# Group norm by chunk with w_out split by k, and the router's chain in another order

## What was changed

Two changes in one kernel. First, the group norm is done for each chunk of 128 tokens. The centring is one product with `cen` (identity minus the mean's matrix), the squares are spread over their head by a product with `blk`, and the inverse root is Exp(-0.5 Ln(v)). ln_g, ln_b and g are folded into `gT` and `bonus` ahead of it. The first chunk's norm lies inside the second chunk's recurrence. `w_out` takes the attention's half of k (4 to 7) first and the group norm's half (0 to 3) behind it. Second, the second norm takes its inverse root by Ln and Exp too; the router's Exp waits for the negated maximum alone; the gather of the first pass comes ahead of the bias products of `b_down`; the pass counts, the expert row and the weighted selection come behind the first selection, and two memsets ahead of x2.

```diff
@@ -235,6 +235,8 @@
         x_inv = [view(work_f, 3072, [8, HD]), view(ws, 15104, [8, HD])]
         xt_inv = [view(work_f, 3584, [8, HD]), view(ws, 15616, [8, HD])]
         w2 = view(work_f, 4608, [8, HD])
+        gn_sq = [view(ws, 6912 + 1024 * c, [RT, P]) for c in range(2)]
+        gn_y = [view(ws, 7424 + 1024 * c, [RT, P]) for c in range(2)]
         prow = view(ws, 0, [P])
         prow2 = view(ws, 128, [P])
...
@@ -846,6 +848,22 @@
                         mm(B(6)[p0:p0 + HD, m * HD:(m + 1) * HD], kitok[:, h * HD:(h + 1) * HD],
                            vtok[:, 0, h * HD:(h + 1) * HD], start=m == 0, stop=False, skip_group_check=True)
 
+            def group_centre(c, bank):
+
+                pe.wait_ge(S("yo_copied"), c + 1)
+                if c == 0:
+                    pe.wait_ge(*at("cen_ready"))
+                mm(B(bank), cen[:, :], yT[:, 0:RT, c * P:(c + 1) * P], start=True, stop=True)\
+                    .then_inc(S("gn_centred"), 1)
+
+            def group_spread(c, bank):
+
+                pe.wait_ge(S("gn_squared"), c + 1)
+                if c == 0:
+                    pe.wait_ge(S("gn_scaled"), 1)
+                mm(B(bank), blk[:, :], gn_sq[c].rearrange("p m t -> p (m t)"), start=True, stop=True)\
+                    .then_inc(S("gn_spread"), 1)
+
             for c in range(TT):
                 if c == 0:
                     pe.wait_ge(S("ktr_ready"), 4)
@@ -861,9 +879,10 @@
                 if c == 0:
                     for c_ in range(TT):
                         pe.wait_ge(S(f"xt_ready{c_}"), 6)
+                else:
+                    group_centre(0, 6)
+                    pe.wait_ge(S("ada_summed"), 5)
                 ada_product(4 + c, 7)
-                if c:
-                    pe.wait_ge(S("yo_copied"), 1)
                 pe.wait_ge(S("rr_a"), c + 1)
                 pe.wait_ge(S("rr_d"), c + 1)
                 for q in range(8):
@@ -871,6 +890,8 @@
                         last = mm(B(0)[a0:a0 + HD, q * HD:(q + 1) * HD], xt_inv[c][a0:a0 + HD, q, :],
                                   rr[a0:a0 + HD, q, :], start=True, stop=True)
                 last.then_inc(S("w_done"), 1)
+                if c:
+                    group_spread(0, 6)
                 wkv_out(c)
                 ada_turn(4 + c, 7)
                 pe.wait_ge(S("w_copied"), 2 * c + 1)
@@ -895,43 +916,37 @@
                               start=False, stop=m == RT - 1, skip_group_check=True)
                 last.then_inc(S("yo_done"), 1)
 
-            yrf = yT[:, 0:RT, :].rearrange("p m t -> p (m t)")
-            pe.wait_ge(S("yo_copied"), 2)
-            for j in range(2):
-                last = mm(B(j), blk[:, :], yrf[:, 512 * j:512 * (j + 1)], start=True, stop=True)
-            last.then_inc(*mark("gn_mean"))
+            def w_out_part(n, half, ks):
+
+                for jj in range(2):
+                    j = 2 * half + jj
+                    for k in ks:
+                        last = mm(bank2(4 + 2 * (n - 18) + half)[:, jj, :], slot8(pro_slot(n))[:, k, j * P:(j + 1) * P],
+                                  yT[:, k, :], start=k == 4 and jj == 0, stop=k == 3, skip_group_check=True)
+                return last
+
+            group_centre(1, 0)
             pe.wait_ge(S("ada_summed"), 6)
             ada_product(6, 7)
-            ada_product(7, 6)
-            pe.wait_ge(*at("gn_sq"))
-            gsq = work_f[:, 0:1024]
-            for j in range(2):
-                last = mm(B(2 + j), blk[:, :], gsq[:, 512 * j:512 * (j + 1)], start=True, stop=True)
-            last.then_inc(*mark("gn_var"))
+            group_spread(1, 5)
+            ada_product(7, 2)
             ada_turn(6, 7)
-            ada_turn(7, 6)
-            pe.wait_ge(S("ada_summed"), 7)
-            ada_product(8, 7)
-            pe.wait_ge(S("ada_summed"), 8)
-            ada_product(9, 6)
-            ada_turn(8, 7)
-            ada_turn(9, 6)
-
-
+            ada_turn(7, 2)
+            ada_product(8, 1)
+            ada_product(9, 3)
+            ada_turn(8, 1)
+            ada_turn(9, 3)
+            arrived(18)
+            w_out_part(18, 0, range(4, KT))
             pe.wait_ge(*at("y_ready"))
-            for n in (18, 19):
-                arrived(n)
-                if n == 19:
+            w_out_part(18, 0, range(4)).then_inc(S("halves_used"), 1)
+            for half in range(1, 4):
+                n = 18 + half // 2
+                if half == 2:
+                    arrived(19)
                     pe.wait_ge(S("ada_summed"), 10)
-                w = slot8(pro_slot(n))
-                for half in range(2):
-                    b = 4 + 2 * (n - 18) + half
-                    for jj in range(2):
-                        j = 2 * half + jj
-                        for k in range(KT):
-                            last = mm(bank2(b)[:, jj, :], w[:, k, j * P:(j + 1) * P], yT[:, k, :],
-                                      start=k == 0, stop=k == KT - 1)
-                    last.then_inc(S("halves_used"), 1)
+                w_out_part(n, half % 2, range(4, KT))
+                w_out_part(n, half % 2, range(4)).then_inc(S("halves_used"), 1)
 
             pe.wait_ge(*at("x2sq"))
             for k in range(KT):
...
@@ -965,19 +980,8 @@
             last.then_inc(*mark("ranks"))
             pe.wait_ge(*at("wt_ready"))
             for i in range(TT):
-                last = tr(B(0)[0:E_N, i * P:(i + 1) * P], wt[:, i, :])
+                last = tr(B(1)[0:E_N, i * P:(i + 1) * P], wt[:, i, :])
             last.then_inc(*mark("wt_turned"))
-
-            pe.wait_ge(*at("wtT_ready"))
-            pe.wait_ge(S("h2tok_a"), 2)
-            pe.wait_ge(S("h2tok_d"), 2)
-            pe.wait_ge(S("b_down_in"), 16)
-            for m in range(KT):
-                mm(bank2(4 + m // 2)[:, m % 2, :], b_down[:, m * P:(m + 1) * P], gt[0:E_N, 0:T],
-                   start=m % 2 == 0, stop=False, skip_group_check=True)
-
-            pe.wait_ge(S("bgu_in"), 16 * 4)
-
 
             def gather(g):
 
@@ -1005,8 +1009,20 @@
                                   skip_group_check=True)
                 return last
 
+            def down_bias(ms):
+                for m in ms:
+                    mm(bank2(4 + m // 2)[:, m % 2, :], b_down[:, m * P:(m + 1) * P], gt[0:E_N, 0:T],
+                       start=m % 2 == 0, stop=False, skip_group_check=True)
+
+            pe.wait_ge(S("h2tok_a"), 2)
+            pe.wait_ge(S("h2tok_d"), 2)
             gather(1)
+            pe.wait_ge(*at("wtT_ready"))
+            pe.wait_ge(S("b_down_in"), 16)
+            down_bias(range(2))
             turn_x(1)
+            down_bias(range(2, KT))
+            pe.wait_ge(S("bgu_in"), 16 * 4)
             pe.wait_ge(*at("npass_ready"))
             pg = pe.alloc_register("pe_pg")
             pe.reg_mov(pg, 0)
...
@@ -1497,57 +1513,60 @@
                     if l > 1:
                         ac.wait_ge(S(f"xp{c}"), l - 1)
                     A(y_inv[c], q8(B(lv[c][0])), ACT.Copy).then_inc(S(f"y_copied{c}"), 1)
+            def group_square(c, bank):
+                ac.wait_ge(S("gn_centred"), c + 1)
+                A(gn_sq[c], q8(B(bank), RT), ACT.Square).then_inc(S("gn_squared"), 1)
+
+            def group_root(c, bank):
+                ac.wait_ge(S("gn_spread"), c + 1)
+                ch.link(A(gn_sq[c], q8(B(bank), RT), ACT.Ln, bias=small[:, 1:2], scale=1.0 / HD))
+                A(gn_sq[c], gn_sq[c], ACT.Exp, scale=-0.5).then_inc(S("gn_root"), 1)
+
             for c in range(TT):
                 ac.wait_ge(S("r_done"), c + 1)
                 A(rr[:, 0:4, :], q8(B(2)[:, 0:T], 4), ACT.Copy).then_inc(S("rr_a"), 1)
+                if c:
+                    group_square(0, 6)
                 ada_copy(4 + c, 7)
                 ac.wait_ge(S("w_done"), 3 * c + 1)
                 A(uu, q8(B(0)), ACT.Copy).then_inc(S("w_copied"), 1)
+                if c:
+                    group_root(0, 6)
                 ac.wait_ge(S("w_done"), 3 * c + 2)
                 A(w2[HD:P, :, :], q8(B(1)[HD:P, :]), ACT.Copy).then_inc(S("w_copied"), 1)
                 ac.wait_ge(S("yo_done"), c + 1)
                 A(yT[:, 0:RT, c * P:(c + 1) * P], q8(B(4), RT), ACT.Copy).then_inc(S("yo_copied"), 1)
 
-            gsq = view(work_f, 0, [RT, T])
-            gmean = view(work_f, 1024, [RT, T])
-            ac.wait_ge(*at("gn_mean"))
-            for j in range(2):
-                last = A(gmean[:, 2 * j:2 * j + 2, :], bank2(j), ACT.Copy, scale=1.0 / HD)
-            last.then_inc(*mark("gn_meanc"))
-            ac.wait_ge(*at("gn_cent"))
-            A(gsq, yT[:, 0:RT, :], ACT.Square).then_inc(*mark("gn_sq"))
+            group_square(1, 0)
             ada_copy(6, 7)
-            ada_copy(7, 6)
-            ac.wait_ge(*at("gn_var"))
-            for j in range(2):
-                last = A(gmean[:, 2 * j:2 * j + 2, :], bank2(2 + j), ACT.Sqrt, bias=small[:, 1:2], scale=1.0 / HD)
-            last.then_inc(*mark("gn_rs"))
-            ada_copy(8, 7)
```

(154 more changed lines are left out.)

## What the kernel has to compute

```python
    # rwkv7_time_mix, after the recurrence; y is (B, S, 8 heads, 64)
    mean = jnp.mean(y, axis=-1, keepdims=True)
    var = jnp.mean(jnp.square(y - mean), axis=-1, keepdims=True)
    y = ((y - mean) * lax.rsqrt(var + RWKV_LN_EPS)).reshape(B, S, W) * ln_g + ln_b
    bonus = jnp.sum(r_h * k_h * r_k, axis=-1, keepdims=True) * v_h
    y = (y + bonus.reshape(B, S, W)) * g
...
    # hybrid_layer
    mods = jax.nn.silu(c) @ w_ada + b_ada
    x = x + gate1 * (jnp.concatenate([y_rwkv, y_moba], axis=-1) @ w_out)
    h = rms_norm(x, norm2_g) * (1.0 + scale2) + shift2
    y = moe_ffn(h.reshape(B * S, D), ...)
    return x + gate2 * y
...
    # moe_ffn
    logits = (h @ w_router + b_router).astype(jnp.float32)
    top_val, top_idx = lax.top_k(logits, TOP_K)
    weights = jax.nn.softmax(top_val, axis=-1)
    ...
        gu = xb @ w_gate_up[e] + b_gate_up[e]
        gate = jnp.minimum(gu[:, :D_FF], SWIGLU_LIMIT)
        up = jnp.clip(gu[:, D_FF:], -SWIGLU_LIMIT, SWIGLU_LIMIT)
        act = (up + 1.0) * gate * jax.nn.sigmoid(SWIGLU_ALPHA * gate)
        return act @ w_down[e] + b_down[e]
```

## Baseline

| | |
|---|---|
| median of 3 runs | 1650.49 us (1647.32 to 1656.59) |
| the profiled execution: time, span | 1648.1 us, 1646.4 us |
| busy share of the span: PE, DVE, ACT, DMA queue q1 | 93%, 21%, 18%, 73.8% |
| 265 to 288 us, group norm: PE busy, DVE busy, granted clock, DMA share | 14.95 us, 13.07 us, 0.80, 0.71 |
| 288 to 319 us, `w_out`: PE busy, granted clock, DMA share | 30.28 us, 0.92, 1.02 |
| 319 to 334 us, second norm: PE busy, granted clock | 8.53 us, 1.00 |
| 334 to 347 us, router's logits and turns: PE busy, granted clock | 12.79 us, 0.50 |
| 450 to 900 us, expert loop: PE busy, granted clock, DMA share and rate | 431.24 us, 1.00, 1.01, 428 GB/s |
| idle of TensorE ahead of the loop's gate and up products | 43.9 us, ended by DMA into the ring |

### Profiler output for the unedited kernel

The page is one execution under the profiler, slowest core; times in us unless marked ns, Lnnn a source line. Parts: engine busy times, 40 slices in busy tenths (PEclk is TensorE's granted clock), DMA queues, the critical chain, the costliest instruction groups (busy, mean ns, idle before and its releaser), DMA issues.

```text
span 1646.4 us, 20399 instructions
## 1 busy us (share of the span) xinstructions
PE 1538.4 (93%) x8422; PEld 791.8 (48%) x8423; DVE 347.3 (21%) x665; ACT 288.6 (18%) x451; POOL 36.7 (2%) x86
## 2 busy tenths in 40 slices
PE   5999897969999999999999999999999999999998
PEld 3885783743333333333333333333333785788543
DVE  2243433141212111212112121111211232310002
ACT  2223312021112121111111111111111232100000
POOL 5000110000000000000000000000000000000000
PEclk9999997959999999999999999999999999999999
DMA  9632115928999999999999999999999922444420
GB/s 354 245 114 102 53 53 196 376 103 347 428 426 430 428 429 427 430 429 428 429 429 428 428 430 429 428 429 429 428 428 429 341 103 103 154 153 154 153 102 25
DMA packets 75037, 503.22 MB, mean 306 GB/s; under 512 B 5278, under 2 KB 8496, under 8 KB 50416
## 3 DMA queue, kind: packets, MB, share of 16 engines
q1 hardware_dynamic: 72240, 498.22, 73.8%
q10 hardware_dynamic: 2752, 4.34, 0.8%
HBM read 501.49 MB, written 1.05 MB: 305 GB/s over the span
## 4 chain that ended last, share of the span: by engine, by line
PE 70%; DMA 24%; DVE 3%; ACT 2%; ACTq 1%; issue 1%; SPq 0%; DVEq 0%
DMA ring<-in_w_gate_up 23%; PE psum L1039 16%; PE psum L1075 9%; PE psum L1285 6%; PE psum L1300 5%; PE psum L598 5%; PE psum L1107 3%; PE psum L1003 3%; PE psum L531 3%; PE psum L987 2%; PE psum L932 2%; PE psum L1242 2%; PE psum L1310 2%; PE psum L1032 1%; PE psum L645 1%; PE psum L1257 1%
## 5 line engine op out<-in xcount | busy, mean ns | idle before, releaser
L1039 PE MATMUL psum<-ring,work 128*64 128x512 f32 x2048 | 458.1, 598 | 43.9 <-DMA ring<-in_w_gate_up 43.9
L1039 PEld LDWEIGHTS psum<-ring,work 128*64 128x64 f32 x2048 | 140.7, 137 | 359.8 <-issue 270.3
L1075 PE MATMUL psum<-ring,work 128*64 128x512 f32 x1024 | 226.8, 595 | 1.6
L2021 DVE TENSOR_SCALAR work<-psum 128x512 f32<-128x512 f32 x32 | 22.1, 692 | 637.4 <-PE psum L1039 637.4
L1075 PEld LDWEIGHTS psum<-ring,work 128*64 128x64 f32 x1024 | 71.5, 137 | 136.3 <-issue 129.9
L1569 ACT ACTIVATE work<-work 128x512 f32<-128x512 f32 x32 | 20.1, 629 | 441.4 <-DVE work L2021 441.4
L1285 PE MATMUL psum<-xT,ring 128*128 128x256 f32 x448 | 96.9, 379 | 0.0
L1285 PEld LDWEIGHTS psum<-xT,ring 128*128 128x128 f32 x448 | 85.0, 190 | 11.5
L1300 PE MATMUL psum<-ring 128*128 128x512 f32 x192 | 82.6, 592 | 0.0
L598 PE MATMUL psum<-hT,ring 128*128 128x256 f32 (+1 forms) x368 | 80.4, 380 | 1.1 <-DMA ring<-in_w_in 1.1
L598 PEld LDWEIGHTS psum<-hT,ring 128*128 128x128 f32 (+1 forms) x368 | 68.3, 186 | 13.3 <-ACT hT L1375 1.3
(11 more groups left out here) (420 smaller groups left out, 1275.3 us busy)
## 6 DMA issues: line engine op xcount, KB each, us to landing
ring<-in_w_gate_up SPq DMA_DIRECT2D x128, 2048.0 KB, 32.0
ring<-in_w_down SPq DMA_DIRECT2D x72, 2048.0 KB, 35.3
ring<-in_w_ada SPq DMA_DIRECT2D x12, 2048.0 KB, 10.0
ring<-in_w_up SPq DMA_DIRECT2D x8, 2048.0 KB, 7.6
ring<-in_w_in SPq DMA_DIRECT2D x6, 2048.0 KB, 14.1
ring<-in_w_out SPq DMA_DIRECT2D x4, 2048.0 KB, 8.1
ring<-in_w_in_sb SPq DMA_DIRECT2D x4, 2048.0 KB, 22.8
ring<-in_w_mem_kv SPq DMA_DIRECT2D x1, 2048.0 KB, 8.9
```

Source lines behind the costliest of these rows:

```text
L1039: ins = mm(B(1 + u)[CAP * h:CAP * (h + 1), :], xe[:, k % 4, k // 4, :], w[:, k % 2, c0:c0 + 512], start=False, stop=k == KT - 1)
L1075: last = mm(B(3)[CAP * h:CAP * (h + 1), :], act[:, k % 4, k // 4, :], w[:, k % 4, 512 * h:512 * (h + 1)], start=k == 0, stop=k == KT - 1)
```

## Forecast, written ahead of the run

One serial chain through TensorE, VectorE and ScalarE ahead of the weight-stream-bound expert loop sets the pace. Terms 6.5 + 2 + 1.2 + 7.5 = 17 us, all ahead of the loop, give 1634 us, range 1627 to 1642.

## On the chip

Run time went down by 1.3%.

The changed kernel takes 1630.52 us (median of 4 runs, 1623.04 to 1633.52) against 1653.26 us for the kernel before (4 runs, 1647.32 to 1656.59): ratio 0.9873, 95% interval 0.9845 to 0.9901. The profiled execution took 1627.95 us, its span 1626.2 us, 20.2 us less than before; the mean granted clock rose from 0.976 to 0.982.

The account below looks back on a forecast made before the run.

Parts of the forecast that it names:

- The full ring: Before the loop: DMA engines nearly idle, ring full, so a loop starting x us sooner should end x us sooner.
- Group norm: Ahead of w_out: first chunk's norm inside the second chunk's recurrence; w_out starts at about 281.5, 6.5 us sooner.
- The split by k: In w_out: taking k in two halves should hide a wait of little size.
- Clock at w_out: At w_out: TensorE no longer comes from an idle gap at half clock, another 2 us.
- Second norm: Norm behind w_out: the 1.75 us reciprocal becomes an Exp of 0.5 us, saving 1.2 us.
- Router: Logits to loop: gather starts about 350 instead of 362.5, six of eight bias products follow; about 7.5 us sooner.
- The slower side: In w_out: TensorE's clock stays at its lower level, costing some 27 us, ending at 1661 us; slower 0.02.

## Afterwards

### Why the prediction held, and where its terms were off

The forecast was 1634 us, 16.5 us under 1650.49, within 1627 to 1642; measured were 1630.52 us and a fall of 22.7 us in the medians, 20.2 us in the profiled spans.

**The cause.** The chain ahead of the expert loop became 19.1 us shorter, and the loop, bound by its weight stream, ended as much sooner. In eight kernels whose loops began anywhere from 352.0 to 371.1 us, the time from the first gate and up product to the end was 1273.3 to 1275.5 us. Two parts of nearly equal weight made the chain shorter, and they add within the spread of the runs: the group norm's part alone took 1641.26 us (9.1 less than the kernel before it), the router's with the second norm's root alone 1638.38 us (12.0 less), both at once 19.9 us less than that same kernel.

**How the terms met.** The forecast added 6.5 us for the group norm, 2 for the clock, 1.2 for the second norm and 7.5 for the router. The trace has 6.5, 0.8, 0.5 and 11.0 us, and 0.2 us in the logits. That the sum came within 2 us of the 19.1 us is in part luck: the clock and the second norm were put 1.9 us too high, the router 3.5 us too low.

**The full ring.** That the ring is full and waiting, so that a sooner loop ends as much sooner, was right. With the first six expert loads held back by 12.6 us, beyond their place in the kernel before, the kernel took 1628.95 us, no more than with them early: the earlier issue of the loads was no part of the gain.

**Group norm, 6.5 us.** The size was right (w_out starts 6.47 us sooner). The forecast explained it above all by the first chunk's norm running inside the second chunk's recurrence; what was taken away is mostly VectorE's reciprocal of 6.55 us. With the norm left whole behind the recurrence, w_out unsplit, and only Sqrt and reciprocal replaced by Ln and Exp (1.06 us for the Exp), the stretch from the end of the recurrence to w_out fell from 23.26 to 17.77 us. That kernel took 1630.41 us in the median, but of runs from 1622.50 to 1636.51 us. The chunks shorten the stretch to 14.91 us, 2.86 us more, and make the second chunk's recurrence longer by about 1.5 us (18.55 instead of 17.07), with two new products of 2.07 and 1.13 us in it. The split by k was to hide a small wait; in the changed kernel it hides none, since y is complete at 277.67 us and TensorE reaches w_out at 281.70, held by the ada products. In the kernel with the whole norm and the new root TensorE waited 1.82 us there.

**Clock at w_out, 2 us.** Half of this step failed. w_out did run at the upper level throughout (granted 1.00, 27.79 us instead of 30.28, so 2.49 us less). TensorE came to it straight from the ada products; before, it had stood idle for 7.53 us, and w_out began at the lower level (granted 0.50 from 288.17 to 292 us). But the sum of squares behind it then ran in part at half clock, 5.41 us instead of 3.72, so 0.8 us remained. So it is in all eight kernels: in the five with the norm by chunk w_out took 27.79 and the sum of squares 5.41 us; in the three with the whole norm 29.58 to 30.28 and 3.72 us. Why the lower level moved to the sum of squares stays open, as TensorE came to it in either case from w_out at full clock and 3.3 us of idle. "TensorE: Matmul & The Clock Gate" of the Trainium skill, section "HAM oscillation — how this bites in real kernels", says that a long wait for data makes TensorE slow down again; the trace agrees for w_out, which started slow behind 7.5 us of idle. A long wait is not all of it here: with the whole norm and the new root w_out began slow, too (granted 0.59 from 289.9 to 294 us), behind 1.82 us.

**Second norm, 1.2 us.** From the root to the scaling of h it is 2.29 us before and 0.95 after, 1.34 us less. ScalarE could start the last step only 0.85 us behind VectorE's scaling, because its copy of the ada products stood in the way, so about half a microsecond reached TensorE. This gain needs the group norm's new root too: with the router's part and the second norm's root alone the stretch stayed at 2.24 us, because ScalarE came from the group norm's Sqrt and loaded a table between Ln and Exp, 1.28 us. In the changed kernel Ln and Exp follow each other with no load.

**Router, 7.5 us.** This is the term that was mis-sized: from the turns of h to the loop it measured 11.0 us (28.64 to 17.60). The forecast let the gather start 12.5 us sooner and the six bias products behind it take 5 us of that back. The gather came 13.7 us sooner, counted from the turns, and 2.7 us were taken back: the six products took 4.28 us, 0.71 each instead of the 0.90 of the kernel before, as part of them ran at the upper clock level (granted 0.64 from 346 to 350 us).

With the bias products put ahead of the gather again and all else kept, the gather began 13.44 us behind the turns instead of 20.06, 6.6 us sooner. Of these 6.6 us the Exp's place is 2.3 us (put behind the copies alone, the gather came that much later, and the kernel took 1632.75 us), and the table load that no longer stands ahead of it 1.3 us. The rest, 3 us, is left by subtraction. About 2 us of it fit the counts and two memsets that stood ahead of VectorE's copy of the turned weights: that copy began 2.4 us behind the end of TensorE's turn before and 0.4 us in this kernel; but they were not moved alone. Some half microsecond is the clock (6.74 us for the bias products instead of 7.19).

The other 4.4 us (11.0 - 6.6) lie behind the start of the gather or belong to its place. Putting the bias products back in front cost 3.3 us in the profiled execution and 4.7 us in the medians (1635.23 us, with runs that overlap those of the changed kernel). The 1.1 us between 3.3 and 4.4 are not the order: with the bias products ahead in both, gather to loop took 8.58 us before and 7.43 us in this kernel, where the granted clock from 350 us to the loop was 0.97. The 11.0 us themselves are of one pair of profiles; three others with the same router code took 14.94, 17.60 and 19.53 us from the turns to the loop.

**The slower side.** TensorE did not stay at half clock in w_out; it was granted 1.00 there.

### What to carry to other kernels

Ahead of a loop that is bound by a stream with a full ring, every microsecond of the serial chain counts once; find there the long VectorE reciprocal and the ScalarE work that stands in the queue in front of what the chain needs. Try the cheapest single exchange first: here a root by Ln and Exp gave 5.5 us with a few changed lines, and the norm by chunk with split products some 1.4 us more by one pair of profiles. Before an operand's product is split to start early, see whether TensorE would be free at that time.

### What the runs showed of the hardware

- **The clock's return is not the same in each execution.** In four profiled kernels with the same router code the stretch from the turns of h to the first gate and up product took 14.94, 17.60, 17.60 and 19.53 us, although the gather started 6.33 or 6.34 us behind the turns in all. In the kernel with the router's part alone TensorE ran at 1.00 from 356 to 360 us and its last six bias products took 2.85 us; with the loads held it ran at 0.50 from 344 to 350 us and they took 5.48. A difference of 4 us from one profile of such a stretch means little.
- **The same holds ahead of the stretch.** In three kernels with the same code up to the group norm the recurrence ended at 264.91, 267.77 and 272.14 us. The granted clock from 220 us to the second chunk's ada product was 0.95, 0.90 and 0.83.
- **Ln and Exp shared a table where the kernel's own load of it still stood.** All eight kernels load the set `natural_log_exp_and_others` by name ahead of the attention (`preload_act_table_set`, a load between 136.9 and 138.6 us), and the attention's Exp runs on it. With the group norm's root changed too, no load came from there to the expert loop: Ln and Exp of both norms and the router's Exp used it. With the router's part alone the group norm's Sqrt brought its own table, and then two loads of 1.28 us came, one ahead of Ln and one between Ln and Exp. "ScalarE: Activation LUTs" of the Trainium skill, section "Table sets: the hidden batching unit", says that Ln and then Exp take one load, as one set holds both. That agrees with the changed kernel; with the set not named again behind Sqrt it was two loads here, and the measurement decides.
- **A table load cost its own 1.28 us and no more.** Exp began at 329.99 us, right behind the load from 328.70. The same page, in "What ACT_TABLE_LOAD costs", states about 1.28 us for the load, as here, and a drain of 1.38 us beside it, which this row does not show.
- **VectorE's reciprocal is 5.3 times as long as its multiply.** It takes 6.55 us for 128x1024 where a multiply of the same shape takes 1.23 us, and 1.75 us for 128x256.
